# The sample's score table asked for later in the last stage, and its selection begun later

## The chip, the core and the metric

The kernel runs on one core of one Trainium2 chip. The metric is the device time of one execution in microseconds. A core has a matrix engine (TensorE), a vector engine (VectorE), an activation engine (ScalarE), a general engine (GpSimd) and a synchronisation engine (SyncE, in the code `sp`), each with its own instruction stream. They wait for each other through semaphores. Sixteen DMA engines move data between the device memory and the on-chip memory. Nearly all transfers of the stage studied here are issued from SyncE's stream, one after the other.

## What is computed

One inference step of a one-layer hybrid decoder: a recurrent branch (RWKV-7) and a sparse attention branch over the same projected input, merged with gates, then a gated feed-forward network with a causal convolution. There are 1040 prompt rows (16 learned ones and 1024 given) and 64 sample rows (8 sequences of 8 queries, each with 8192 cached positions). The core of the reference, cut:

```python
h = rms_norm(x, lp['norm1_g']) @ lp['w_in']
p_r, p_a, g_r, g_a = split_cols(h)
y_r, s_fin, shift_last = rwkv7_branch(p_r, shift_prev, s_prev, lp)
q, k, v, qi, wi, ki = dsa_project(p_a, pos)
y_a = attend(q, k, v, qi, wi, ki)          # sample rows: top 256 of 8200 scored positions
merged = (jax.nn.sigmoid(g_r) * (y_r @ lp['w_br_rwkv'])
          + jax.nn.sigmoid(g_a) * (y_a @ lp['w_br_attn']))
x = x + merged @ lp['w_out']
f, conv_last = conv_ffn(rms_norm(x, lp['norm2_g']), conv_prev, lp)
x = x + f
```

For the sample rows, every query scores its cached positions (`score = sum of relu(qi . ki) * wi` over the heads), the 256 highest are selected, and attention runs over these alone.

## The kernel before

All stages but the last lie ahead of the change: the input projections, the prompt's attention, the sample's scores (written to device memory as `SC_dram`, 128 x 4100 numbers: each of the 64 queries has two halves of its 8200 scores on two partitions), and the recurrence. They end at about 1476 us.

The last stage, `tail` (the printed functions), holds the activations with channels on the partitions and takes the 1104 rows in three groups (`g` = 0, 1, 2) of `W` = 368 columns. For each group:

1. **Branch.** Sixteen units `u` = 0..15, in eight pairs. A pair is one channel tile `t` of 128 channels, unit 2t from the recurrent branch and unit 2t+1 from the attention branch. A unit is four products of 128 x 128 by 128 x 368, each two passes on TensorE (L1959), so 8 passes a unit. One weight tile (`WM`, 512 KB, two buffers) serves a pair; `load_wm` (L1834) asks for weight tile i when the two units that used its buffer are done. ScalarE applies the sigmoid to a gate tile (`G`, 184 KB, four buffers, `load_gate`, L1845, which waits until the unit four before is merged). VectorE multiplies gate and product (L2326, L2329) and adds the pair (L2331) into `MT`; then it counts `merged`.
2. **Projection.** Eight tiles (L1971, 16 passes each) over the eight tiles of `MT`, with weight tiles 8 to 15 through the same two buffers. VectorE adds the input `XR` (`load_x`, two buffers, each asked for when an earlier addition is done) and keeps the sum as `X1` (L2339). ScalarE squares it (L2137). In group 0 TensorE sums the squares with a product with ones (L1932), of tile t - 2 behind tile t, the last two behind the last tile.
3. **Scaling.** ScalarE takes the root (L2143), VectorE the reciprocal (L2357) and eight scaled tiles `XN` (L2362).
4. **Up, gate and down.** 22 tile pairs (L1997), convolution and gate on GpSimd, ScalarE or VectorE, then eight tiles down (L2013).

TensorE writes units and projection tiles to three banks in turn (`take`, L1922): a new tile waits until VectorE has read the one three before.

The selection of the sample's 256 best positions runs on VectorE, between its other work, in group 0 and part of group 1. It is 96 steps in 32 rounds of three (`topk`, L2300): a maximum of eight (L2303), their indices (L2306), and a match-and-replace that takes them out of the table, with two small copies (L2309 to L2311). Each runs over all 4100 columns of `SC`. The steps are placed by hand: in group 0 one behind each of the units 3, 7, 11 and 15 (steps 0 to 3), one behind each of the first seven projection tiles (steps 4 to 10), then steps 11 to 61 behind the scaling, and so on. Before step 0, VectorE waits for the table (`sc_in`) and adds `late` (L2474), which masks positions that a query may not see.

SyncE's order at the head of group 0 is also written by hand: recurrent output, weight tile 0, gate 0, attention output, two constants, `late`, the table, gate 1, weight tile 1, gates 2 and 3, weight tile 2, and so on (L1880 to L1894).

Of the kernel before, what the change touches and what calls it, by code (L numbers as in the profile page):

```python
# [1735 lines left out]
def tail(nc, I, S, SC_dram, gates, yr_dram, ya_dram, v_out, conv_out, y, ident):  # L1736
# [4 lines left out]
    with ExitStack() as sc:  # L1741
        sc.enter_context(nc.cleanup_on_exit())
        def sb(name, shape, dt=F32):
            return sc.enter_context(nc.sbuf_tensor(f"tl_{name}", shape, dt))
        Z = sb("Z", [128, 16 * 1024])
        KV = Z[:, :].rearrange("p (n t c) -> p n t c", n=16, t=2)
        SC = Z[:, 0:HALF]
# [26 lines left out]
        late = sb("late", [128, QS])  # L1774
# [56 lines left out]
        with nc.Block() as block:  # L1831
            @block.sync
            def _(sp):
                def load_wm(i):  # L1834
                    g, m = i // 16, i % 16
                    if i >= 2:
                        q = (i - 2) % 16
                        if q < KD:
                            sp.wait_ge(branched, 16 * ((i - 2) // 16) + 2 * q + 2)
                        else:  # L1840
                            sp.wait_ge(projected, KD * ((i - 2) // 16) + q - KD + 1)
                    src = I["wb"][:, m] if m < KD else I["wo"][:, m - KD]
                    sp.dma_start(WM[:, i % 2, :], src).then_inc(wm_in[i % 2], 16)

                def load_gate(u):  # L1845
                    g, i = u // 16, u % 16
                    if u >= 4:
                        sp.wait_ge(merged, u - 3)
                    sp.dma_start(G[:, u % 4, :], gates[KD * (i % 2) + i // 2][:, col(g)]).then_inc(g_in[u % 4], 16)

                def load_x(i):
                    if i >= 2:
                        sp.wait_ge(x1_done, 16 * ((i - 2) // KD) + (i - 2) % KD + 1)
                    sp.dma_start(XR[:, i % 2, :], I["xt"][:, i % KD, col(i // KD)]).then_inc(xr_in[i % 2], 16)

                def load_up(i):
                    if i >= 2:
                        sp.wait_ge(b_done, i - 1)
                    sp.dma_start(WU[:, i % 2, :], I["wu"][:, i % NF]).then_inc(wu_in[i % 2], 16)

                def load_down(i):
                    if i >= 3:
                        sp.wait_ge(half_done, i - 2)
                    t, h = i // 2 % KD, i % 2
                    sp.dma_start(WD[:, i % 3, :], I["wd"][:, t, HALF_F * 128 * h:HALF_F * 128 * (h + 1)]
                                 ).then_inc(wd_in[i % 3], 16)

                def send_rows(g):
                    for i in range(6):
                        r, n = row_blocks[i // 2]  # L1870
                        sp.wait_ge(row_read, 6 * g + i + 1)
                        sp.dma_start(y[W * g + r:W * g + r + n, 512 * (i % 2):512 * (i % 2) + 512],
                                     YROW[0:n, i % 2, :]).then_inc(y_out[i % 2], 16)

                for g in range(3):
                    if g == 1:
                        sp.wait_ge(branched, 16)
                    if g == 2:
                        sp.wait_ge(summed, 16)
                    sp.dma_start(YT[:, 0], yr_dram[:, :, col(g)]).then_inc(yr_in, 16)  # L1880
                    load_wm(16 * g)
                    load_gate(16 * g)
                    w = W if g < 2 else PW
                    sp.dma_start(YT[:, 1, :, 0:w], ya_dram[:, :, W * g:W * g + w]).then_inc(ya_in, 16)
                    if g == 0:
                        for dst, src in ((ones[:, :], I["ones_all"]), (gains[:, :, :], I["gains"])):
                            sp.dma_start(dst, src).then_inc(small_in, 16)
                        sp.dma_start(late[:, :], I["late"]).then_inc(sc_in, 16)
                        sp.dma_start(SC, SC_dram).then_inc(sc_in, 16)
                    for t in range(KD):  # L1890
                        if t:
                            load_wm(16 * g + t)
                            load_gate(16 * g + 2 * t)
                        load_gate(16 * g + 2 * t + 1)  # L1894
                    if g == 0:
                        for dst, src in ((pti[0:64, :], I["pt_query"]), (pti[64:128, :], I["pt_query"]),
                                         (own[:, :], I["own"]), (QTS[:, :, :], S["qT"]), (KTS[:, :, :], S["kT"]),
                                         (VN[:, :], v_out[TP:R, :])):
                            sp.dma_start(dst, src).then_inc(list_in, 16)
                        sp.dma_start(cw[:, :, :], I["conv_wb"]).then_inc(conv_in, 16)  # L1900
                        sp.dma_start(cst[:, :, :, :], I["conv_state"]).then_inc(conv_in, 16)
                    for t in range(KD):
                        load_wm(16 * g + KD + t)
                        load_x(KD * g + t)
                    load_up(NF * g)
                    load_up(NF * g + 1)
                    if g:
                        send_rows(g - 1)
                    for f in range(2, NF):
                        load_up(NF * g + f)  # L1910
                    for i in range(2 * KD):
                        load_down(2 * KD * g + i)
                sp.wait_ge(conv_last, NF)
                sp.dma_start(conv_out, CL[:, :, :, :]).then_inc(conv_sent, 16)
                send_rows(2)
                for i in range(2):
                    sp.wait_ge(y_out[i], 16 * 9)
                sp.wait_ge(conv_sent, 16)
# [380 lines left out]
            def _(dve):  # L2299
                def topk(i):  # L2300
                    r = i // 3
                    if i % 3 == 0:
                        dve.max(v8[:, :], SC)  # L2303
                        dve.drain()
                    elif i % 3 == 1:
                        dve.max_index(i8[:, :], v8[:, :], SC)  # L2306
                        dve.drain()  # L2307
                    else:
                        dve.match_replace(SC, v8[:, :], SC, TAKEN)  # L2309
                        dve.tensor_copy(VAL[:, 8 * r:8 * r + 8], v8[:, :])  # L2310
                        dve.tensor_copy(IDX[:, 8 * r:8 * r + 8], i8[:, :])  # L2311
                        dve.drain()

                def steps(a, b):
                    for i in range(a, min(b, 96)):
                        topk(i)

                def branch(g, u):
                    t, j = u // 2, u % 2
                    i = 16 * g + u  # L2320
                    x = G[:, i % 4, :]
                    dve.wait_ge(g_ready, i + 1)
                    dve.wait_ge(branched, i + 1)
                    b = bank("branch", g, u)[:, 0:W]
                    if j == 0:
                        dve.tensor_tensor(MT[:, t, :], x, b, ALU.mult)  # L2326
                        dve.drain().then_inc(freed[use["branch", g, u] % 3], 1)
                    else:
                        dve.tensor_tensor(x, x, b, ALU.mult)  # L2329
                        dve.drain().then_inc(freed[use["branch", g, u] % 3], 1)  # L2330
                        dve.tensor_tensor(MT[:, t, :], MT[:, t, :], x, ALU.add)  # L2331
                        dve.drain()
                    dve.drain().then_inc(merged, 1)
# [131 lines left out]
                for g in range(3):  # L2465
# [3 lines left out]
                        dve.drain().then_inc(joined, 1)  # L2469
                    for u in range(16):  # L2470
                        branch(g, u)
                        if g == 0 and u == 1:
                            dve.wait_ge(sc_in, 32)
                            dve.tensor_tensor(SC[64:128, HALF - QS:HALF], SC[64:128, HALF - QS:HALF],  # L2474
                                              late[64:128, :], ALU.add)
                            dve.drain()
                        if u % 4 == 3:
                            if g == 0:
                                steps(u // 4, u // 4 + 1)
                            if g == 1:  # L2480
                                steps(78 + u // 4, 79 + u // 4)
                    for t in range(KD):
# [207 lines left out]
```

## Time and profile before

| | us |
|---|---|
| three runs: lowest, median, highest | 2899.74, 2907.88, 2908.56 |
| the profiled execution | 2886.82 |
| its span | 2885.0 |
| TensorE busy | 2676.2 (93%) |
| VectorE busy | 1543.2 (53%) |
| ScalarE busy | 808.6 (28%) |
| GpSimd busy | 274.3 (10%) |

The profile is one execution. Its times are microseconds from the start of its span. PE is TensorE's matrix multiplication, PEld its weight load, DVE is VectorE, ACT ScalarE, POOL GpSimd and SPq the issue of a transfer by SyncE. Tensors of the last stage are named `tl_...`; `tl_Z` is one large tensor in which the table, the weight tiles, the gates and the branch inputs lie, so a transfer is told by its source: `in_wb` the branch weights, `in_wo` the projection weights, `SC_dram` the table. `tl_X` is the sum, `tl_XN` the scaled tiles, `tl_HT` in the branch the merged tiles. PEclk is the clock that TensorE was granted, as a share of 2.4 GHz.

### The profile page before, as it was taken

What the parts mean: (1) busy time and instruction counts of PE and PEld (TensorE: products, weight loads), DVE (VectorE), ACT (ScalarE), POOL (GpSimd) and SP (SyncE); (2) the same over time, 40 slices, a digit from 0 to 9 for tenths busy, and PEclk for the clock granted to TensorE, in tenths of its full rate; (3) what the DMA queues carried; (4) which work ended last, traced back from release to release, by engine and by line L of the source; (5) the groups of instructions that cost most, each with busy time, mean ns of one, the idle gap of its engine ahead of it and who ended that gap; (6) DMA issues with size and microseconds to landing.
All of it is one profiled execution on the core that took longest, in us unless ns stands there. A gap on an engine that the chain in (4) does not pass through costs nothing. (4 is left out here: it accounts for less than half of the span.)

```text
span 2885.0 us, 45093 instructions
## 1 busy us (share of the span) xinstructions
PE 2676.2 (93%) x17968; PEld 1655.5 (57%) x17968; DVE 1543.2 (53%) x2834; ACT 808.6 (28%) x1791; POOL 274.3 (10%) x313
## 2 busy tenths in 40 slices
PE   8998999989975987889969999999999999999997
PEld 5554566656643322778845666655666665656664
DVE  2116888874333438476648999967853322221111
ACT  2215222015433444011111333012335321144411
POOL 0000111000000000000000222000344430000000
PEclk9999999999996985898989999999999999999999
DMA  5101112221104440000044223244356552523322
GB/s 208 32 13 38 61 69 84 69 61 43 39 24 153 135 125 0 27 19 18 12 144 135 102 107 113 101 150 145 107 193 198 188 184 86 182 95 116 119 95 74
DMA packets 86786, 278.53 MB, mean 97 GB/s; under 512 B 18488, under 2 KB 42648, under 8 KB 74224
## 3 DMA queue, kind: packets, MB, share of 16 engines
q1 hardware_dynamic: 74800, 224.58, 22.7%
q0 software_dynamic: 11776, 51.07, 5.5%
q8 instruction: 142, 2.33, 0.3%
q14 instruction: 68, 0.56, 0.1%
HBM read 242.72 MB, written 32.16 MB: 95 GB/s over the span
## 5 line engine op out<-in xcount | busy, mean ns | idle before, releaser
L1997 PE MATMUL tl_P<-tl_XN,tl_WU 128*128 128x368 f32 x2112 | 663.1, 476 | 5.9 <-DVE tl_XN L2362 5.0
L1997 PEld LDWEIGHTS tl_P<-tl_XN,tl_WU 128*128 128x128 f32 x2112 | 403.3, 192 | 259.2 <-issue 13.9
L393 PE MATMUL dp_PS<-xT,dp_W 128*128 128x368 f32 x1440 | 457.6, 476 | 0.0
L393 PEld LDWEIGHTS dp_PS<-xT,dp_W 128*128 128x128 f32 x1440 | 271.9, 192 | 163.4 <-issue 5.3
L2013 PE MATMUL tl_P<-tl_HT,tl_WD 128*128 128x368 f32 x1056 | 332.1, 473 | 0.0
L2013 PEld LDWEIGHTS tl_P<-tl_HT,tl_WD 128*128 128x128 f32 x1056 | 199.3, 190 | 125.0 <-issue 4.1
L672 DVE TENSOR_SCALAR_CACHE_REDUCE dp_EQ<-dp_SCORE,dp_trial 16x1040 f32<-16x1040 f32 (+6 forms) x217 | 215.7, 994 | 21.8 <-issue 1.3
L148 PE MATMUL pa_PG<-pa_W,xT 128*128 128x402 f32 (+1 forms) x576 | 198.8, 505 | 7.5 <-DMA pa_W<-in_w_dsa 7.5
L148 PEld LDWEIGHTS pa_PG<-pa_W,xT 128*128 128x128 f32 (+1 forms) x576 | 107.1, 187 | 94.2 <-issue 14.3
L2303 DVE MAX8 tl_v<-tl_Z 128x8 f32<-128x4100 f32 x32 | 141.8, 4432 | 3.7 <-issue 1.9
L1959 PE MATMUL tl_P<-tl_Z 128*128 128x368 f32 x384 | 124.0, 485 | 20.5 <-DMA tl_Z<-in_wb 14.1
L2306 DVE FIND_INDEX8 tl_i<-tl_v,tl_Z 128x8 uint32<-128x4100 f32 x32 | 141.5, 4423 | 0.0
L2309 DVE MATCH_REPLACE8 tl_Z<-tl_v,tl_Z 128x4100 f32<-128x4100 f32 x32 | 141.2, 4414 | 0.0
L2293 POOL DMA_INDIRECT tl_Z<-in_cache_kv,tl_PHT x128 | 123.1, 962 | 109.9 <-PE tl_P L2064 73.8
L2137 ACT ACTIVATE tl_SQ<-tl_X 128x368 f32<-128x368 f32 x44 | 22.4, 510 | 358.7 <-DVEq L2346 199.2
L1971 PE MATMUL tl_P<-tl_HT,tl_Z 128*128 128x368 f32 x384 | 120.1, 473 | 0.2 <-issue 0.2
L1959 PEld LDWEIGHTS tl_P<-tl_Z 128*128 128x128 f32 x384 | 74.7, 196 | 69.1 <-DMA tl_Z<-in_wb 14.9
L2173 ACT ACTIVATE tl_T<-tl_P,tl_cw 128x368 f32<-128x368 f32 (+1 forms) x66 | 42.2, 640 | 238.5 <-PE tl_P L1997 238.5
L2111 DVE TENSOR_TENSOR tl_C<-tl_T 128x304 f32<-128x304 f32 x22 | 10.5, 476 | 171.6 <-ACTq L2185 171.6
L1971 PEld LDWEIGHTS tl_P<-tl_HT,tl_Z 128*128 128x128 f32 x384 | 73.0, 190 | 46.2 <-issue 0.7
L2345 DVE TENSOR_TENSOR tl_X<-tl_X,tl_P 128x368 f32<-128x368 f32 x24 | 12.9, 538 | 155.7 <-PE tl_P L2013 155.4
L746 DVE CUSTOM_DVE_ANT_0 dp_P<-dp_PS,dp_SCORE 128x1024 f32<-128x1024 f32 (+7 forms) x64 | 48.5, 758 | 65.0 <-PE dp_PS L439 57.2
(380 smaller groups left out, 3485.3 us busy)
## 6 DMA issues: line engine op xcount, KB each, us to landing
tl_WU<-in_wu SPq DMA_DIRECT2D x66, 1024.0 KB, 4.7
tl_WD<-in_wd SPq DMA_DIRECT2D x48, 704.0 KB, 3.9
dp_W<-in_w_rw SPq DMA_DIRECT2D x15, 1024.0 KB, 4.9
tl_Z<-in_wb SPq DMA_DIRECT2D x24, 512.0 KB, 3.6
tl_Z<-in_wo SPq DMA_DIRECT2D x24, 512.0 KB, 3.6
gates<-dp_PX SPq DMA_DIRECT2D x16, 552.0 KB, 3.4
tl_Z<-gates SPq DMA_DIRECT2D x48, 184.0 KB, 3.7
PM_dram<-dp_PMT SPq DMA_DIRECT2D x14, 552.0 KB, 2.7
```

The source lines that it names most:

```text
L148: last = pe.matmul(PG[0:n, c, 0:NC4], xT[:, k, r:r + n], W[:, c, k, :], start=k == 0, stop=k == KD - 1)
L393: last = pe.matmul(bank(f)[:, 0:w], W[:, t // 2 % 2, k, 128 * (t % 2):128 * (t % 2) + 128], xT[:, k, c:c + w], start=k == 0, stop=k == KD - 1)
L672: dve.tensor_scalar(EQ[0:n, 0:m], scored_of(j), values(n, x), None, op, ALU.add, accum_out=result[0:n, x:x + 1])
L746: dve.tensor_tensor_reduce(out=P[0:n, s, 0:m], in0=scores_of(u)[0:n, 0:m], in1=mask, scale=1.0, scalar=-3.4e38, op0=ALU.add, op1=ALU.max, ...
L1959: last = pe.matmul(out[:, 0:W], WM[:, i % 2, o:o + 128], YT[:, j, k, :], start=k == 0, stop=k == 3)
L1971: last = pe.matmul(out[:, 0:W], WM[:, i % 2, 128 * k:128 * k + 128], MT[:, k, :], start=k == 0, stop=k == KD - 1)
L1997: last = pe.matmul(out[:, 0:W], WU[:, i % 2, o:o + 128], XN[:, k, :], start=k == 0, stop=k == KD - 1)
L2013: last = pe.matmul(out[:, 0:W], WD[:, i % 3, 128 * e:128 * e + 128], HT[:, f, :], start=f == 0, stop=f == NF - 1)
L2293: pool.indirect_dma_start(out=KV[:, n % 16, t, :], out_offset=None, in_=I["cache_kv"], in_offset=bass.IndirectOffsetOnAxis(ap=PHT[:, 64 * ...
L2303: dve.max(v8[:, :], SC)
L2306: dve.max_index(i8[:, :], v8[:, :], SC)
L2309: dve.match_replace(SC, v8[:, :], SC, TAKEN)
```

## The change

SyncE issues the loads of `late` and of the table no longer behind the two constants, but in the loop over the pairs, at t = 2 behind gate 5, so behind weight tile 2 and ahead of weight tile 3. VectorE waits for the table, adds `late` and begins the selection behind unit 7, no longer behind units 1 and 3. The steps 0 to 3, which stood behind units 3, 7, 11 and 15, now stand so: step 0 behind unit 7, step 1 behind unit 11, steps 2 and 3 behind unit 15. All other steps keep their place.

```diff
                     if g == 0:
                         for dst, src in ((ones[:, :], I["ones_all"]), (gains[:, :, :], I["gains"])):
                             sp.dma_start(dst, src).then_inc(small_in, 16)
-                        sp.dma_start(late[:, :], I["late"]).then_inc(sc_in, 16)
-                        sp.dma_start(SC, SC_dram).then_inc(sc_in, 16)
                     for t in range(KD):
                         if t:
                             load_wm(16 * g + t)
                             load_gate(16 * g + 2 * t)
                         load_gate(16 * g + 2 * t + 1)
+                        if g == 0 and t == 2:
+                            sp.dma_start(late[:, :], I["late"]).then_inc(sc_in, 16)
+                            sp.dma_start(SC, SC_dram).then_inc(sc_in, 16)
...
                     for u in range(16):
                         branch(g, u)
-                        if g == 0 and u == 1:
+                        if g == 0 and u == 7:
                             dve.wait_ge(sc_in, 32)
                             dve.tensor_tensor(SC[64:128, HALF - QS:HALF], SC[64:128, HALF - QS:HALF],
                                               late[64:128, :], ALU.add)
                             dve.drain()
                         if u % 4 == 3:
-                            if g == 0:
-                                steps(u // 4, u // 4 + 1)
+                            if g == 0 and u >= 7:
+                                steps((0, 0, 1, 2)[u // 4], (0, 1, 2, 4)[u // 4])
                             if g == 1:
                                 steps(78 + u // 4, 79 + u // 4)
```

## Rows read from the trace of the kernel before

**Rows 1.** The page's first part: busy time, share of the span, instructions.
```profile
PE 2676.2 (93%) x17968; PEld 1655.5 (57%) x17968; DVE 1543.2 (53%) x2834; ACT 808.6 (28%) x1791; POOL 274.3 (10%) x313
```

**Rows 2.** The chain that ended last, 1460 to 1640: start us, us, what.
```profile
1481.84 10.21 DMA tl_Z<-in_wb
...
1492.09 34.91 PE tl_P L1959 x112
...
1527.09 0.54 DVE tl_Z L2329
...
1533.05 0.54 DVE tl_X L2339
...
1554.67 0.40 issue
...
1571.33 0.54 DVE tl_X L2339
```

**Rows 3.** Timeline, branch units: start us, us, engine, what [idle before, its releaser].
```profile
1482.51 7.55 PE L1959 MATMUL tl_P<-tl_Z 128*128 128x368 f32 x16 [12.08 <-DMA tl_Z<-in_wb]
...
1492.09 34.89 PE L1959 MATMUL tl_P<-tl_Z 128*128 128x368 f32 x112 [2.04 <-DMA tl_Z<-in_wb]
...
1497.41 0.54 DVE L2329 TENSOR_TENSOR tl_Z<-tl_Z,tl_P 128x368 f32<-128x368 f32 x1 [1.94 <-PE tl_P L1959]
...
1498.07 0.54 DVE L2331 TENSOR_TENSOR tl_HT<-tl_HT,tl_Z 128x368 f32<-128x368 f32 x1
...
1503.37 0.54 DVE L2326 TENSOR_TENSOR tl_HT<-tl_Z,tl_P 128x368 f32<-128x368 f32 x1
```

**Rows 4.** Timeline, transfers issued by SyncE.
```profile
1476.67 0.58 SPq L1880 DMA_DIRECT2D tl_Z<-yr_dram  x1
...
1480.25 0.48 SPq L1888 DMA_DIRECT2D tl_late<-in_late  x1
1480.77 0.55 SPq L1889 DMA_DIRECT2D tl_Z<-SC_dram  x1
...
1481.84 0.48 SPq L1843 DMA_DIRECT2D tl_Z<-in_wb  x1
...
1490.09 0.33 SPq L1843 DMA_DIRECT2D tl_Z<-in_wb  x1
1490.46 2.51 SPq L1849 DMA_DIRECT2D tl_Z<-gates  x2
```

**Rows 5.** Landings: the table; then L1843 (weights), 1476 to 1530, min/median/max.
```profile
tl_Z<-SC_dram SPq DMA_DIRECT2D x1, 2050.0 KB, 9.6
...
DMA to landing us min/median/max: 3.5/3.7/10.2
```

**Rows 6.** Stretches: from:to, us, busy by engine, PEclk, DMA share, GB/s.
```profile
1476.00:1478.00 2.00, 0.00 (x0) 0.00 (x0) 0.00 (x0) 0.00 (x0) 0.16 (x2) 0.50 0.00 0
...
1477.00:1482.50 5.50, 0.00 (x0) 0.00 (x0) 0.00 (x0) 0.00 (x0) 0.00 (x0) 0.50 0.81 280
...
1482.00:1492.00 10.00, 7.55 (x16) 4.19 (x16) 1.08 (x2) 2.30 (x3) 0.00 (x0) 0.74 1.04 408
...
1496.00:1498.00 2.00, 2.00 (x8) 1.24 (x7) 0.54 (x1) 0.00 (x0) 0.00 (x0) 1.00 0.00 0
...
1576.00:1577.00 1.00, 0.00 (x0) 0.00 (x0) 0.92 (x2) 0.00 (x0) 0.00 (x0) 0.50 0.00 0
```

**Rows 7.** Timeline, VectorE's selection steps behind the scaling.
```profile
1581.06 0.09 DVE L2309 MATCH_VALUE_LOAD tl_Z<-tl_v,tl_Z 128x8 f32 x1
...
1585.77 4.43 DVE L2303 MAX8 tl_v<-tl_Z 128x8 f32<-128x4100 f32 x1
```

**Rows 8.** Timeline, TensorE's projection tiles and the last sum of squares.
```profile
1542.68 5.11 PE L1971 MATMUL tl_P<-tl_HT,tl_Z 128*128 128x368 f32 x16
...
1548.25 5.11 PE L1971 MATMUL tl_P<-tl_HT,tl_Z 128*128 128x368 f32 x16
...
1572.56 0.89 PE L1932 MATMUL tl_P<-tl_SQ,tl_ones 128*128 128x368 f32 x2 [1.27 <-ACT tl_SQ L2137]
```

## The prediction

> **What bounds the kernel now.** Start with the page's engine table. TensorE is busy for 93% of the span, so a change elsewhere counts only where TensorE waits for it [rows 1]. Next take the chain that ended last, restricted to the head of the last stage. It has three links, and they decide this case [rows 2].
>
> Link 1 is a transfer: the chain spends 10.21 us on the second weight tile (number 1; tiles and units are counted from 0 here). In the timeline the first 16 passes of TensorE end at 1490.05 (1482.51 + 7.55) and the next begin at 1492.09, after 2.04 us of standing still for that tile [rows 3]. The reason is in the order of SP's issues and in the landings: the 2050 KB table was issued at 1480.77, ahead of a gate tile and of the weight tile at 1481.84, and took 9.6 us to land. The branch weight tiles take 3.7 us in the median; this one, with 10.2, is the longest [rows 4, 5].
>
> Link 2 is TensorE, 34.91 us of branch tiles without a gap.
>
> Link 3 is VectorE, from 1527.09 on. It is easily missed, because TensorE looks full there. The chain passes from a selection step to an addition (L2339) and on to the next step, up to the eighth addition at 1571.33. Between the first addition (1533.05) and the eighth it holds one real gap, 0.40 us at 1554.67; all else is VectorE's work with its usual gaps of some 0.04 us [rows 2]. A tile thus costs VectorE 38.28 / 7 = 5.47 us, and TensorE 5.57 (1542.68 to 1548.25). They run neck and neck and VectorE ends last: TensorE's last sum waits 1.27 us for its square, and root, reciprocal, scaling and the whole next loop hang on it [rows 8].
>
> **Part 1: the two loads go behind the third weight tile.** SP no longer issues 'late' (0.48 us) and the table (0.55), with their gaps 1.10 us, ahead of gate 1 and weight tile 1, so the tile is issued at 1480.74. And 2.10 MB less stand in front of it. The queue had moved 1.54 MB by 1482.5 (280 GB/s) and then ran at 408 GB/s [rows 4, 6]. Up to and with the tile there are now 3.00 MB (736 KB twice, two weight tiles of 512, two gate tiles of 184, and 72 of constants). They have moved at 1486.1 and the tile lands near 1487, three microseconds before its use. The wait of 2.04 us goes.
>
> What is late next? Weight tile 2 is asked for when pair 0 is done, at 1490.09 as before; with 3.7 us it is there before its use at 1495.03 (two units of 34.89 / 14 = 2.49 us on). Gate 4 follows at 1490.46. Gate 5 waits for the merge of unit 1. VectorE's operation came 0.41 us behind TensorE after unit 3 (1497.00, 1497.41), and the merge was over 1.20 us after that (1498.61); counted from 1490.05, gate 5 is issued at 1491.73, 'late' at 1492.14, **the table at 1492.66**. Weight tile 3 is asked for when pair 1 is done, at 1495.03, and so stands behind the table in the same queue.
>
> By the same account as now: nothing moved before 1478.0, 1.33 us after the first issue, so the table moves from 1494.0 to 1499.15 (2.10 MB at 408 GB/s), and the tile (0.52 MB) until 1500.43. In the run of before, the same sum puts the last byte of the table at 1489.5 and that of tile 1 at 1491.25; they landed at 1490.37 and 1492.05, 0.8 to 0.9 later. So tile 3 lands at about 1501.3, and TensorE wants it at 1500.0 (four units behind 1490.05): a new wait of 1.3 us. Bounds: none, if the tile lands within 3.7 us as others do; 3.9 us, if the table takes 9.6 us from its issue as now (1502.26) and the tile follows 1.7 behind (1503.9). I take 1.3, since it rests on the rate and the lag that the rows of before show for both transfers: **a gain of 2.04 - 1.3 = 0.74 us**, between +2.04 and -1.9 [rows 3 to 6]. Gates 6 and 7, queued behind that tile, land by about 1502.5, before unit 6 ends on TensorE (1503.8).
>
> A rule to weigh: the Trainium skill, "DMA: Bandwidth & Descriptors", Anatomy of one DMA, fits a transfer on the GpSimd path as 2.0 us plus its bytes at 436 GB/s. By that the table lands at 1499.5, the tile 1.2 us behind, the wait is 0.7, and the sum below comes to 3.6 us instead of 4.2. Its Specifications give a core some 358 GB/s of HBM; by that the 2.62 MB need 7.3 instead of 6.4 us and the net is 5.1. The trace's 408 GB/s lies between; the sum does without both.
>
> The wait for the table costs VectorE nothing: unit 7 ends on TensorE at about 1506.3, six microseconds after the landing. What hides it is gone only in a case where the table lands more than that later. But the 0.17 us addition now stands ahead of the first maximum, 0.35 us with its gaps. After the maximum behind unit 3, VectorE had read unit 4 by 1503.91, and TensorE needed that bank five units behind 1492.09, at 1504.54: of 0.63 us of room 0.3 is left behind unit 7. Nothing to 0.2 us; I take zero [rows 3].
>
> **Part 2: the selection steps.** Their number is the same, their places differ. Before, one each stood behind units 3, 7, 11 and 15. Now one stands behind 7 and 11, and **two behind 15**, match-and-replace and a maximum. The step at unit 3 lay beside TensorE's work, and taking it away gains nothing. The second at unit 15 is not covered, as link 3 starts there. It costs 4.71 us, read where the same two steps follow each other directly (1581.06 to 1585.77) [rows 7]. The gap at 1554.67 takes up 0.36 of it (0.40 less the usual 0.04). So the eighth addition comes 4.71 - 0.36 = 4.35 us later against unit 15 [rows 2].
>
> Does that lag strike TensorE too? The fourth projection tile (1542.68) needs the bank of the first, whose addition moves to 1533.05 + 4.71 = 1537.76: in time. Sums need squares later than that. On SP, the weight tile for that fourth tile is queued behind an input tile that waits for the first addition: issued at 1538.7, with 3.7 us there at 1542.4, 0.3 before its use; the later ones have more, VectorE's tile being 0.1 us shorter. And if one were late, TensorE by then has over 4 us to spare against VectorE. Nothing is added [rows 2, 5, 8].
>
> A side effect on the clock: TensorE's pause from 1573.45 (1572.56 + 0.89) saw its granted clock at 0.50, which is 1.2 of 2.4 GHz, by 1576 [rows 6, 8]. Now the last two squares come a VectorE tile (5.47 us) apart with one sum of 0.6 us between them, so it stands 4.8 us before the last sum, not 1.27. If that is then done at 1.2 GHz, its two passes take 0.6 us each, as the first eight did (7.55 - 2.49 = 5.1 us for them), not 0.31: nothing to 0.6 us. I take 0.6, since the pause nearest in length had that effect. The next loop starts at 1.2 GHz in either kernel.
>
> **The sum.** -0.74 + 4.35 + 0.60 = **+4.2 us**. Everything behind the scaling starts from it (TensorE's next loop, VectorE's further steps, GpSimd's gate work), so it arrives at the end in full. The profiled execution took 2886.82 us (span 2885.0) and would take 2891.0. The three runs shown have a median of 2907.88, 21 us above it; the same on top gives 2912.1, 0.14% more.
>
> **The rivals.**
> (a) Weight tile 3 is in time although it stands behind the table. Gain 2.04, net +2.9, time 2910.8. For it: the queue has nothing to do from 1496 to 1498 now [rows 6], so there is room. Against it: tile 1 waited behind the table. The Trainium skill, "DMA: Bandwidth & Descriptors", Queues, rings and completion order, says that engines take descriptors in ring order while completions need not follow the order of issue; this is the case in which that matters. 15%.
> (b) The table takes 9.6 us again: wait 3.9, net +6.9, time 2914.8. Against it: much of those 9.6 us was spent behind the 2.3 MB issued earlier. 12%.
> (c) The change doesn't do what it says: tile 1 still waits 2.04 us for the other head loads. 4.95 and the new wait of 1.3 make +6.3, time 2914.2. The bytes speak against it. 5%.
> (d) The other side, not slower: VectorE has room in the projection that the chain doesn't show, and TensorE sets its end. Then the lag sinks into it and only the transfer counts, -0.7 to -2.0 us, time 2907.2 to 2905.9. The point from which it decides is 4.7 us of room over seven tiles; [rows 2] show 0.36. 5%.
> The forecast has 61%; 2% is for what I don't see.
>
> **How the numbers follow.** About 0.3%, 8.7 us, is what a measurement of this kernel can tell from no change. No case reaches it by itself; +4.2 to +7 does together with scatter (the runs shown span 2899.74 to 2908.56), in about one of ten. Hence slower 0.11, within 0.84, and faster 0.05, which is scatter with (a) or (d). The range: the costs from +2.3 (gain 2.04, no clock term) to +7 give 2910.2 to 2914.9; one run shown lies 8 us below the median, so I open it to 2902 and 2919.
>
> **What would show it.** Right: no pause of TensorE behind its first 16 branch passes; one of 1 to 2 us before the seventh unit; match-and-replace and maximum back to back ahead of the first addition L2339, which comes 4.7 us later against unit 15; the last sum waiting 4 to 5 us. Wrong: no pause at the seventh unit (a), a table landing after 9 us or more (b), a pause still at the third unit (c), or gaps of more than 1 us in sum between the first and the eighth addition (d). The forecast fails as a whole if a later stage turns out to wait for something that doesn't start from this scaling.

## The result: 0.17% slower, and the profile after

Over 20 runs each, the changed kernel has a median of 2910.74 us (2903.43 to 2917.97) against 2905.16 us (2898.75 to 2909.83) before. The ratio is 1.0017 with a 95% interval of 1.001 to 1.0024: +4.9 us, between +2.9 and +7.0. The forecast was +4.2 us and 2912.1.

The profiled executions can't be compared by their spans: 2885.0 before, 2911.5 after, 26.5 us apart where the medians are 5.6 apart. The last part of the experiments shows why. What can be compared is a **stretch**: from TensorE's first branch pass in group 0 to its first pass in the next loop. It was 1577.70 - 1482.51 = 95.19 us and is 1580.86 - 1480.66 = 100.20, which is +5.01. The end of the stretch before:

```profile
1577.70 22.56 PE L1997 MATMUL tl_P<-tl_XN,tl_WU 128*128 128x368 f32 x64 [4.25 <-DVE tl_XN L2362]
```

The chain that ended last, after (start us, us, what), beside [rows 2]:

```profile
1480.66 12.41 PE tl_P L1960 x32
...
1493.09 6.92 DMA tl_Z<-in_wb
...
1500.05 25.02 PE tl_P L1960 x80
...
1525.16 0.54 DVE tl_Z L2330
...
1526.53 4.49 DVE tl_Z L2310 x2
...
1531.25 4.43 DVE tl_v L2304
...
1535.83 0.54 DVE tl_X L2340
...
1557.46 0.40 issue
...
1574.12 0.54 DVE tl_X L2340
...
1574.79 0.52 ACT tl_SQ L2138
1575.30 0.04 issue
1575.35 1.61 PE tl_P L1933 x2
1576.96 0.02 issue
1576.98 0.58 ACT tl_RS L2144
```

Line numbers behind the edit are one higher than before. The transfer of a weight tile is still in the chain, but it is tile 3, asked for at 1493.09, and no longer tile 1. Behind unit 15 two steps stand in the chain ahead of the first addition, where one stood.

TensorE's timeline after, its passes and what ended each pause, beside [rows 3, 8]:

```profile
1480.66 17.34 PE L1960 MATMUL tl_P<-tl_Z 128*128 128x368 f32 x48 [12.35 <-DMA tl_Z<-in_wb]
1500.05 25.00 PE L1960 MATMUL tl_P<-tl_Z 128*128 128x368 f32 x80 [2.04 <-DMA tl_Z<-in_wb]
...
1569.95 0.89 PE L1933 MATMUL tl_P<-tl_SQ,tl_ones 128*128 128x368 f32 x2 [1.18 <-ACT tl_SQ L2138]
1575.35 1.59 PE L1933 MATMUL tl_P<-tl_SQ,tl_ones 128*128 128x368 f32 x2 [4.51 <-ACT tl_SQ L2138]
1580.86 19.51 PE L1998 MATMUL tl_P<-tl_XN,tl_WU 128*128 128x368 f32 x57 [3.92 <-DVE tl_XN L2363]
```

The pause behind the first 16 passes is gone. One of the very same 2.04 us stands behind 48 passes, ahead of the seventh unit. The last sum waits 4.51 us instead of 1.27 and takes 1.59 instead of 0.89.

The stretch splits at two points, unit 15's first VectorE operation (L2329, now L2330) and the eighth addition:

| us | before | after | difference |
|---|---|---|---|
| first branch pass to unit 15 | 1527.09 - 1482.51 = 44.58 | 1525.16 - 1480.66 = 44.50 | -0.08 |
| unit 15 to the eighth addition | 1571.33 - 1527.09 = 44.24 | 1574.12 - 1525.16 = 48.96 | +4.72 |
| eighth addition to the next loop | 1577.70 - 1571.33 = 6.37 | 1580.86 - 1574.12 = 6.74 | +0.37 |

So the move of the table gained nothing, the second step behind unit 15 cost all of itself, and the clock added a little.

SyncE's issues after, beside [rows 4], and the table's landing:

```profile
1488.14 0.33 SPq L1843 DMA_DIRECT2D tl_Z<-in_wb  x1
1488.52 1.34 SPq L1849 DMA_DIRECT2D tl_Z<-gates  x2
1489.90 0.43 SPq L1894 DMA_DIRECT2D tl_late<-in_late  x1
1490.37 0.43 SPq L1895 DMA_DIRECT2D tl_Z<-SC_dram  x1
1493.09 0.33 SPq L1843 DMA_DIRECT2D tl_Z<-in_wb  x1
```
```profile
tl_Z<-SC_dram SPq DMA_DIRECT2D x1, 2050.0 KB, 8.4
```

And the stretches of the queue after (from:to, us, busy by engine, PEclk, DMA share, GB/s), beside [rows 6]:

```profile
1490.00:1492.00 2.00, 2.00 (x8) 1.17 (x7) 0.54 (x1) 0.00 (x0) 0.00 (x0) 1.00 1.09 378
1492.00:1500.00 8.00, 6.00 (x20) 3.39 (x18) 2.70 (x5) 1.02 (x2) 0.00 (x0) 1.00 0.96 383
...
1574.00:1576.00 2.00, 0.65 (x1) 0.50 (x2) 0.54 (x1) 1.20 (x2) 0.00 (x0) 0.50 0.02 4
```

The table landed at 1498.8 and tile 3 1.2 us behind it, at 1500.0. Before, tile 1 had landed 1.7 us behind it. The queue ran at 383 GB/s there, not at 408, and the last sum ran at half of TensorE's clock.

### The profile page after: what moved, and what is told of

It is laid out like the page before. It is cut to its first block, busy times and chain, and to the rows that moved or that the text cites. A ratio compares the mean times of both kernels' runs of the same rounds, so it can differ in the third digit from the quotient of the medians.

```text
span 2911.5 us, 45093 instructions
## 1 busy us (share of the span) xinstructions
PE 2676.9 (92%) x17968; PEld 1651.2 (57%) x17968; DVE 1542.1 (53%) x2834; ACT 808.5 (28%) x1791; POOL 273.4 (9%) x313
## 4 chain that ended last, share of the span: by engine, by line
PE 43%; DVE 2%; another core or an unknown queue 1%; DMA 1%; issue 1%; DVEq 1%; ACT 1%; POOL 0%; ACTq 0%; POOLq 0%; SPq 0%
PE tl_P L1998 22%; PE tl_P L2014 11%; PE tl_P L1960 4%; PE tl_P L1972 3%; PE tl_P L2044 1%; PE tl_P L2065 1%; PE tl_P L2033 1%; DVE tl_Z L2310 0%; DVE tl_v L2304 0%; DVEq L2308 0%; DMA tl_Z<-in_wb 0%; PE tl_P L2025 0%; DMA out_y<-tl_YROW 0%; PE tl_P L2027 0%
## 5 line engine op out<-in xcount | busy, mean ns | idle before, releaser
L1960 PE MATMUL tl_P<-tl_Z 128*128 128x368 f32 x384 | 125.2, 488 | 20.8 <-DMA tl_Z<-in_wb 14.4
L1960 PEld LDWEIGHTS tl_P<-tl_Z 128*128 128x128 f32 x384 | 75.1, 197 | 70.1 <-DMA tl_Z<-in_wb 15.4
```

What stands on the lines that cost most here:

```text
L1960: last = pe.matmul(out[:, 0:W], WM[:, i % 2, o:o + 128], YT[:, j, k, :], start=k == 0, stop=k == 3)
```

## The experiments

The theory after the result: the pause is queueing behind the table's bytes and merely changed its place; the doubled step behind unit 15 is the whole loss, since VectorE's steps and additions set the end of the projection. The rivals were that the table's new place costs something itself, and that TensorE sets that end. The first four kernels ran on one chip, the other four on another.

**The steps alone (e1).**

```diff
-                        if g == 0 and u == 1:
+                        if g == 0 and u == 7:
                             dve.wait_ge(sc_in, 32)
...
-                                steps(u // 4, u // 4 + 1)
+                                steps((0, 0, 1, 2)[u // 4], (0, 1, 2, 4)[u // 4])
```

> Loads where they were before, waits and selection steps placed as in the changed kernel (steps 0, 1, and 2 with 3, behind units 7, 11 and 15). Measure: from the first branch pass of group 0 to the first pass of the next loop, 95.19 us in the kernel before and 100.20 in the changed one. Theory (the doubled step behind unit 15 is the whole cost): TensorE's pause of 2.0 us stays at the third unit, the eighth addition comes 4.7 us later against unit 15, and the stretch is 100.2 to 100.4 us; total +5 us. Rival (the table's new place costs, the steps are hidden): 95.2 us, total +0.

TensorE's timeline in e1:

```profile
1481.19 7.86 PE L1959 MATMUL tl_P<-tl_Z 128*128 128x368 f32 x16 [12.22 <-DMA tl_Z<-in_wb]
1490.64 34.89 PE L1959 MATMUL tl_P<-tl_Z 128*128 128x368 f32 x112 [1.59 <-DMA tl_Z<-in_wb]
...
1575.82 1.60 PE L1932 MATMUL tl_P<-tl_SQ,tl_ones 128*128 128x368 f32 x2 [4.51 <-ACT tl_SQ L2137]
1581.33 19.02 PE L1997 MATMUL tl_P<-tl_XN,tl_WU 128*128 128x368 f32 x54 [3.92 <-DVE tl_XN L2362]
```

The pause is at its old place (1.59 us, behind first passes that took 7.86 us and not 7.55), and the stretch is 100.14 us: with the loads where they were, the loss is all there in the trace. The timed ratio says less: 1.0008 (0.9998 to 1.0017), +2.3 us with an interval from -0.6 to +4.9. It holds the 4.9 only at its edge, and no change as well, so the runs of e1 alone don't show the loss.

**The loads alone (e2)**, against the kernel before; the two loads at the head go, as in the change:

```diff
+                        if g == 0 and t == 2:
+                            sp.dma_start(late[:, :], I["late"]).then_inc(sc_in, 16)
+                            sp.dma_start(SC, SC_dram).then_inc(sc_in, 16)
...
-                        if g == 0 and u == 1:
+                        if g == 0 and u == 7:
...
-                                steps(u // 4, u // 4 + 1)
+                                steps(u // 4 - 1, u // 4)
...
-                                steps(4 + t, 5 + t)
+                                steps(3 + t, 4 + t)
...
-                        steps(11, 62)
+                        steps(10, 62)
```

> Loads as in the changed kernel, but one step behind each of the units 7, 11 and 15 and one behind each of the first seven projection tiles, so the step left over goes behind the scaling. Theory: the pause of 2.0 us only changes its place, to the seventh unit; the addition chain is as long as before; stretch 95.1 to 95.3 us, total within 1 us of before. Rival (the recorded sum: the move of the loads gains 0.7 us): 94.5 us. Second rival (the scans set the later loop too, so that the step behind the scaling costs its 4.7 us): stretch 95.2 us and total +4.7.

The stretch is 1575.89 - 1480.78 = 95.11 us against 95.19: the moved table gains nothing and costs nothing. The pause is 2.17 us, at the seventh unit. But the second rival held too, on the far side of the stretch, and the forecast of a total within 1 us missed there. TensorE's timeline in the down stage of e2:

```profile
1823.66 13.77 PE L2014 MATMUL tl_P<-tl_HT,tl_WD 128*128 128x368 f32 x44
1840.00 1.59 PE L1933 MATMUL tl_P<-tl_SQ,tl_ones 128*128 128x368 f32 x2 [2.56 <-ACT tl_SQ L2138]
1841.38 14.67 PE L2014 MATMUL tl_P<-tl_HT,tl_WD 128*128 128x368 f32 x44
```

The second addition of the down stage, with four steps ahead of it, comes after TensorE's need now. With the clock fallen for the sum and the first passes behind it, that costs about 4 us: from the next loop's start to the chain's first branch pass of group 1 (L1959, L1960) it is 347.4 us (1923.32 - 1575.89), against 342.5 after (1923.31 - 1580.86) and 343.3 before. A step put behind the scaling is not free. In the runs: 1.0009 (0.9998 to 1.002), +2.6 us, between -0.6 and +5.8, which tells the 4 us neither from nothing nor from the rival's 4.7.

**The table earlier, where the queue is idle (e3)**, against the kernel before; the two loads at the head go here too:

```diff
+                        if g == 0 and t == 1:
+                            sp.dma_start(late[:, :], I["late"]).then_inc(sc_in, 16)
+                            sp.dma_start(SC, SC_dram).then_inc(sc_in, 16)
...
-                        if g == 0 and u == 1:
+                        if g == 0 and u == 3:
```

> The kernel before with late and table asked for behind gates 2 and 3, where the queue had nothing to do until weight tile 2, and the wait at unit 3 in place of unit 1; all steps as before. Theory (the pause is queueing behind the table and nothing else): weight tile 1 in time, weight tile 2 behind the table at the latest 0.3 us late; stretch 93.1 to 93.6 us, total -1.7 to -2.1 us. Rival (a table of this size costs its pause wherever it stands): 95.2 us.

TensorE's timeline in e3:

```profile
1474.88 41.87 PE L1960 MATMUL tl_P<-tl_Z 128*128 128x368 f32 x128 [12.20 <-DMA tl_Z<-in_wb]
...
1567.46 32.99 PE L1998 MATMUL tl_P<-tl_XN,tl_WU 128*128 128x368 f32 x100 [4.26 <-DVE tl_XN L2363]
```

All 128 passes run without a pause; the stretch is 92.58 us, 2.6 less than before. That is 0.5 below the range foretold. The pause accounts for 2.04 of the gain; the passes themselves took 41.87 us against 7.55 + 34.89 = 42.44 before. Part of these 0.57 us is chance: over the first 6.5 us behind the first pass the mean granted clock was 0.68 in e3 and 0.64 in the kernel before, and between 0.59 and 0.73 in the ten executions, whatever the kernel. The table took 10.2 us here, longer than in either kernel, and cost nothing: what counts is whose bytes wait behind it. The runs give 0.9984 (0.9973 to 0.9994), -4.7 us, between -7.9 and -1.7.

**The table in two halves (e4)**, against the changed kernel:

```diff
-                        if g == 0 and t == 2:
-                            sp.dma_start(late[:, :], I["late"]).then_inc(sc_in, 16)
-                            sp.dma_start(SC, SC_dram).then_inc(sc_in, 16)
+                        if g == 0 and t in (2, 3):
+                            c0, c1 = ((0, HALF // 2), (HALF // 2, HALF))[t - 2]
+                            if t == 2:
+                                sp.dma_start(late[:, :], I["late"]).then_inc(sc_in, 16)
+                            sp.dma_start(SC[:, c0:c1], SC_dram[:, c0:c1]).then_inc(sc_in, 16)
...
-                            dve.wait_ge(sc_in, 32)
+                            dve.wait_ge(sc_in, 48)
```

> The changed kernel with the table in two halves of its columns, one behind gate 5, one behind gate 7. Theory (queueing by bytes): weight tile 3 stands behind 1.05 MB instead of 2.10 and lands 2.6 us sooner, no pause at the seventh unit, none at the ninth above 0.5 us; stretch 98.2 us. Rival (the tile is late for another reason, such as its issue at the end of pair 1): pause 2.0 us as in the changed kernel, 100.2 us.

TensorE's timeline in e4:

```profile
1479.06 42.19 PE L1962 MATMUL tl_P<-tl_Z 128*128 128x368 f32 x128 [12.25 <-DMA tl_Z<-in_wb]
...
1543.28 5.21 PE L1974 MATMUL tl_P<-tl_HT,tl_Z 128*128 128x368 f32 x16 [0.41 <-DMA tl_Z<-in_wo]
...
1577.06 23.26 PE L2000 MATMUL tl_P<-tl_XN,tl_WU 128*128 128x368 f32 x67 [3.92 <-DVE tl_XN L2365]
```

No pause, and 98.00 us, 2.2 less than the changed kernel with the same steps. Half the bytes ahead of tile 3 are enough to have it in time. The 0.41 us further down is the wait for the fifth projection tile's weights, which in the changed kernel and its like are asked for later, behind a load that waits for an addition. One execution, 2909.6 us.

**One step less in the projection (e5)**, made in the kernel before:

```diff
-                            if g == 0:
+                            if g == 0 and t < KD - 2:
                                 steps(4 + t, 5 + t)
...
-                        steps(11, 62)
+                        steps(10, 61)
...
-                                steps(62, 64)
+                                steps(61, 63)
...
-                                steps(64 + 2 * t, 66 + 2 * t)
+                                steps(63 + 2 * t + (t > 4), 65 + 2 * t + (t >= 4))
```

> The kernel before with no selection step behind the seventh projection tile; the following steps each move up a place, and the fifth tile of the down stage takes three steps instead of two, where VectorE has over 2 us to wait. Theory (VectorE's chain of steps and additions sets the end of the projection): the last addition then follows TensorE by 0.4 us, 1.0 us sooner; stretch from the first branch pass to the next loop 94.2 us instead of 95.2. Rival (d) of the prediction (TensorE sets that end, VectorE has room): 95.2 us.

The chain that ended last in e5, at the end of the projection:

```profile
1556.12 0.62 PE tl_P L1932 x2
1556.73 4.96 PE tl_P L1971 x16
1561.69 0.03 issue
1561.72 0.02 DVEq L2338
1561.74 0.04 issue
1561.79 0.54 DVE tl_X L2339
```

The chain now runs through TensorE's projection tiles; 0.1 us behind the eighth follows its addition. The stretch is 1568.15 - 1473.96 = 94.19 us, exactly 1.0 less. So in the kernel before, VectorE had no room: it set the end by 1.0 us, and with a step less TensorE does.

**Both gains together (e6)**, the diffs of e3 and e5.

> The table behind gates 2 and 3 and one step less in the projection, as in e3 and e5 together. Theory: both gains add up, stretch 91.6 us (e3 92.6, less 1.0), total -3 to -3.6 us against before. Rival (once the table's pause is gone, the step is covered): 92.6 us, total as e3. Second rival (the steps moved up meet their limit in the down stage, as the one step more of e2 did): stretch 91.6, but 2 to 4 us lost between the two stretches.

TensorE's timeline in e6:

```profile
1479.66 41.71 PE L1960 MATMUL tl_P<-tl_Z 128*128 128x368 f32 x128 [11.94 <-DMA tl_Z<-in_wb]
...
1571.05 29.38 PE L1998 MATMUL tl_P<-tl_XN,tl_WU 128*128 128x368 f32 x87 [4.25 <-DVE tl_XN L2363]
```

The stretch is 1571.05 - 1479.66 = 91.39 us, 3.8 less than before, and from there to group 1's first pass it is 343.1 us (1914.11 - 1571.05): nothing is given back in the down stage. The runs give 2902.98 us and a ratio of 0.9977 (0.9968 to 0.9985), -6.7 us, between -9.3 and -4.4. It is faster than the kernel before, timed beside it, and has the lowest ratio of the kernels timed; its interval overlaps that of e3, so the runs don't rank these two.

**Both kernels once more (e7, e8).**

> The kernel before, profiled once more. The profile of before shows no pause of ScalarE of over 5 us in the first attention slots of group 1, those of the changed kernel and of e1 to e4 one of 25 to 27 us. Theory (it comes with the execution, not with the change, and the profile of before was an exception): this one has it too, and its span is some 2905 us. Rival (the change and its variants cause it): no pause, span near 2885 us. Stretch of group 0 95.2 us in either case.

> The changed kernel, profiled once more beside e7 on the same chip. Stretch 100.2 us, pause of TensorE of 2.0 us at the seventh unit, last sum 4.5 us late. By the theory that the group 1 pause belongs to the execution, its span is 4 to 6 us above that of e7 where both have the pause.

The pause in group 1 is there in the kernel before too. The row of e7's chain, and that of the changed kernel's first profile:

```profile
2157.56 24.93 another core or an unknown queue
```
```profile
2151.57 26.91 another core or an unknown queue
```

But both forecasts of the spans missed: e7 has 2915.2, not 2905, and e8 2907.9, 7.3 below e7 and not 4 to 6 above. An execution's span is the sum of three parts, and only the middle one belongs to the change:

| us | stages ahead | stretch | the rest | span |
|---|---|---|---|---|
| before | 1482.5 | 95.2 | 1307.3 | 2885.0 |
| after | 1480.7 | 100.2 | 1330.6 | 2911.5 |
| e7, before again | 1485.8 | 96.8 | 1332.7 | 2915.2 |
| e8, after again | 1474.8 | 100.0 | 1333.1 | 2907.9 |

The stages ahead of the change scatter by 11 us between these four. The rest is 1330 to 1337 us in nine of the ten executions profiled; the 1307.3 of the first one, without the pause in group 1, was the exception, by some 24 us.

e7's stretch is 96.8 us, 1.6 longer than that of the same kernel before and than its forecast of 95.2. Its stretches of time show where (columns as above):

```profile
1492.70:1495.20 2.50, 0.00 (x0) 0.00 (x0) 0.60 (x2) 0.51 (x1) 0.00 (x0) 1.00 1.02 397
1495.20:1496.00 0.80, 0.78 (x3) 0.54 (x4) 0.63 (x2) 0.31 (x1) 0.00 (x0) 1.00 1.10 410
1496.00:1498.00 2.00, 2.00 (x5) 1.17 (x4) 0.02 (x1) 0.71 (x2) 0.00 (x0) 0.52 0.87 324
```

Behind the pause for tile 1, 2.54 us here, the granted clock fell from 1.00 to 0.5 for some three microseconds, and the 112 passes took 36.59 us instead of 34.89. In the kernel before and in e1 and e5 that pause left the clock at 1.00.

## Why the prediction was right, and where its terms were off

**Direction and size.** Forecast +4.2 us, measured +4.9 (2.9 to 7.0) in the runs and +5.01 in the stretch. The mechanism was the one given, and the runs show both halves apart: in the traces the steps alone give the whole loss (e1, 100.14), the loads alone nothing (e2, 95.11).

That the sum comes so near is in part luck. It took 0.66 us too much gain for the load and 0.37 too little for the step, and 0.23 too much for the clock, together 0.8 us: 4.21 and 5.01. And the time of 2912.1 lies 1.4 us from the 2910.74 measured because the median before was 2905.16 over 20 runs and not 2907.88, while the medians lie 5.6 apart and not 4.2.

**Part 1, the moved load: right in kind, over-estimated.** The old pause went and a new one came behind the table, at the unit foretold. Forecast was 1.3 us, measured 2.04, so the pause gave back nothing, and the whole part up to unit 15 gained 0.08 where 0.74 had been reckoned. Two figures carried from before fell short: the queue ran at 383 GB/s while it held the table and tile 3 (2.62 MB, 6.85 us instead of 6.4), and, by an estimate from the bytes moved, it began the table about 1.65 us behind its issue, not 1.33, as weight tile 2 and two gates (0.90 MB) were still ahead of it. That leaves a lag of about 1.15 us behind the last byte, the remainder of the same estimate, against 0.8 to 0.9 in the prediction (1490.37 + 1.65 + 6.85 + 1.15 = 1500.0, the landing measured). Against these, the table was issued 0.4 us sooner than foretold, since gate 5 waited less. Rival (a), tile 3 in time, is out; so are (b), as the wait was 2.04 and not 3.9, and (c), as nothing stands at the third unit.

On the weighing: by the fit of the Trainium skill for the GpSimd path ("DMA: Bandwidth & Descriptors", Anatomy of one DMA), an estimate, the table would have landed 6.8 us after its issue. It took 8.4 here on SP's queue, with 0.90 MB ahead of it. The 358 GB/s of the same page's Specifications were the wrong figure to hold against a core that runs alone: the Trainium skill, "HBM Reference", Specifications (TRN2), gives them as the share when both cores of a pair stream, and more for a core that streams alone. The trace, with 383 to 408 GB/s over eight to ten microseconds, agrees with that. The Trainium skill, "DMA: Bandwidth & Descriptors", Queues, rings and completion order, allows completions out of the order of issue. In none of these traces did a weight tile overtake the table ahead of it; it landed 1.2 to 1.7 us behind.

**Part 2, the doubled step: the price was right, the discount wrong.** The 4.71 us of the two steps back to back came as 4.72. The deduction of 0.36 us for the gap at 1554.67 was the failed step. That gap was read as room, VectorE waiting for TensorE. But the row of before already says otherwise: the fifth tile was done at 1548.25 + 5.11 = 1553.36 [rows 8], 1.3 us ahead of the gap. In the changed kernel the gap stands at the same instruction (0.40 us at 1557.46, in the chain above), with that tile done 6.0 us ahead of it, and it stands there in all ten profiled executions. A gap for which the view names no releaser, or one that had long been done, was no room here. What fills it wasn't tried.

**The clock: right that it falls, a little too dear.** The last sum ran at 0.50 of 2.4 GHz after 4.51 us of standing still (4.8 foretold). It cost 0.37 us and not 0.6: 0.7 more for the sum itself, of which 0.3 lay beside ScalarE's table load of 1.28 us. Before, that load had ended last, at 1573.81, with the sum done at 1572.56 + 0.89 = 1573.45, and the root followed it:

```profile
1572.52 1.28 ACT L2143
```

**The cover on SP's queue held only just.** Forecast was 0.3 us to spare for the fourth projection tile's weights, more for later ones. In the changed kernel's first profile TensorE doesn't wait. In e8 it waits 0.34 us for those of the next tile, in e4 0.41, as that load took 4.7 and 4.8 us and not 3.7. The prediction had given the later tiles more than 0.3 us to spare; with a load that slow it wasn't enough. As foretold, a late one costs nothing: the eighth addition in e8 stands 48.96 us behind unit 15, as in the first profile.

**Rival (d), room on VectorE.** Wrong, and e5 shows it: a step taken out moves the end by 1.0 us and brings TensorE into the chain.

That e3 and e6 gain more in the runs (4.7 and 6.7 us) than in their stretch (2.6 and 3.8) isn't explained by a run. It can be argued that they have no early pause behind which the clock can fall, as it did in e7. For e3 the interval holds 2.6; for e6 it begins at 4.4, so there something of 0.6 us at least stays open. The changed kernel gave up that risk too, but its runs show no gain from it.

## What to carry to other kernels

A large load that is moved on its queue may only take its bytes from one tile and lay them on the next, as here; look for the stretch in which the queue is idle and nothing small is asked for behind it (e3), or cut it so that each part fits between two tiles (e4). When hand-placed side work starts later, count the steps that then stand back to back, and lay them against the engine that ends last there, not against the busiest. Moving one out helps only if the place that takes it has room: behind the scaling it had none (e2), in the down stage's fifth tile it had (e6).

## What the runs showed of the hardware that was not expected

- A pause of TensorE of 1.6 to 2.5 us, 7 to 8 us after its start at 1.2 GHz, left the clock at 2.4 GHz in three executions (1.59, 2.04 and 2.05 us) and was followed by its fall in a fourth (e7, 2.54 us, at a cost of 1.7 us). The pause at the seventh unit, also 2.0 to 2.2 us, left it at 2.4 GHz in all three (the 80 passes behind it took 25.00 us in each).
- The same table of 2.10 MB took 8.4, 9.6 and 10.2 us from issue to landing (after, before, e3), with different loads queued ahead of it; its own bytes need about 5.2 us at 408 GB/s, an estimate.
- In group 1, where 128 indirect gathers are issued, ScalarE stood still for 22 to 27 us ahead of an activation that reads TensorE's next tile, in nine of ten profiled executions. The chain puts it down to "another core or an unknown queue". In the changed kernel TensorE meanwhile issued single instructions some two microseconds apart, with nothing named as releaser. The timeline of the changed kernel:

```profile
2158.88 0.19 PEld L1998 LDWEIGHTS tl_P<-tl_XN,tl_WU 128*128 128x128 f32 x1 [0.89 <-issue]
2160.98 0.26 PEld L1998 LDWEIGHTS tl_P<-tl_XN,tl_WU 128*128 128x128 f32 x1 [1.91 <-issue]
...
2166.58 0.28 PEld L2025 LDWEIGHTS tl_P<-tl_NM,tl_E 64*128 64x128 f32 x1 [1.81 <-issue]
```

  The cause wasn't tried. At some 24 us it is five times what this change moved.
